# Feed-forward chunks of eight, eight and six gate units in place of six, eight and eight

**Profile.** The page is one execution under the profiler, slowest core; times in us unless marked ns, Lnnn a source line. Parts: engine busy times, 40 slices in busy tenths (PEclk is TensorE's granted clock), DMA queues, the critical chain, the costliest instruction groups (busy, mean ns, idle before and its releaser), DMA issues.

```text
span 1389.0 us, 26799 instructions
## 1 busy us (share of the span) xinstructions
PE 1347.2 (97%) x9672; PEld 1259.2 (91%) x9672; DVE 963.7 (69%) x1916; ACT 808.5 (58%) x1683; POOL 613.0 (44%) x450
## 2 busy tenths in 40 slices
PE   8999999999999999999999999988999999999997
PEld 7778888798999999999987888878999999999997
DVE  4355555567787777777865666665778777867776
ACT  5354444556655664566645777785566466546653
POOL 3412222154654674376662222212566366536653
PEclk9999999999999999999999999999999999999999
DMA  7324333131323233233322222211222333323332
GB/s 277 92 84 134 107 106 123 62 92 58 101 80 105 92 99 91 93 99 92 99 77 68 81 79 84 96 63 44 78 86 83 103 98 99 93 92 96 96 92 84
DMA packets 64417, 131.14 MB, mean 94 GB/s; under 512 B 7420, under 2 KB 15612, under 8 KB 64288
## 3 DMA queue, kind: packets, MB, share of 16 engines
q1 hardware_dynamic: 58912, 120.16, 27.4%
q10 hardware_dynamic: 5376, 9.29, 1.9%
HBM read 118.85 MB, written 10.57 MB: 93 GB/s over the span
## 4 chain that ended last, share of the span: by engine, by line
PE 88%; DVE 5%; ACT 3%; issue 2%; POOL 1%; DMA 1%; DVEq 1%; ACTq 0%
PE score L1200 30%; PE acc L861 21%; PE turned L1200 11%; PE out_ps L1200 11%; PE turned L984 3%; PE out_ps L1013 3%; PE acc L924 2%; PE score L946 2%; PE score L961 1%; ACT w_hi L1224 1%; DVE work_b L1744 1%; DVE work_c L1714 1%; PE out_ps L1024 1%; PE score L973 1%; DMA m_raw<-in_mem_t 1%
## 5 line engine op out<-in xcount | busy, mean ns | idle before, releaser
L765 POOL TENSOR_TENSOR d_lo<-d_raw,d_hi 128x512 fp32r<-128x512 f32 (+1 forms) x204 | 258.1, 1266 | 243.5 <-ACT d_hi L1452 243.4
L714 POOL TENSOR_TENSOR w_lo<-w_raw,w_hi 128x1024 fp32r<-128x1024 f32 x54 | 132.5, 2454 | 420.2 <-ACT w_hi L1224 420.0
L1915 DVE TENSOR_TENSOR d_lo<-acc,d_hi 128x512 fp32r<-128x512 f32 (+1 forms) x272 | 182.5, 671 | 82.6 <-ACT d_hi L1452 79.7
L1200 PE MATMUL score<-x_hi,d_hi 128*128 128x288 f32 x704 | 210.1, 298 | 6.2 <-issue 6.1
L1452 ACT ACTIVATE d_hi<-acc 128x512 fp32r<-128x512 f32 (+1 forms) x272 | 158.7, 583 | 90.7 <-PE turned L1200 33.5
L1200 PE MATMUL score<-x_lo,d_hi 128*128 128x288 f32 x704 | 208.5, 296 | 0.0
L1200 PE MATMUL score<-x_hi,d_lo 128*128 128x288 f32 x704 | 207.9, 295 | 0.0
L1452 ACT ACTIVATE d_hi<-d_raw 128x512 fp32r<-128x512 f32 (+1 forms) x204 | 125.5, 615 | 79.0 <-PE score L1200 45.2
L861 PE MATMUL acc<-xg_hi,w_hi 128*128 128x288 f32 x640 | 150.1, 316 | 0.0
L1200 PEld LDWEIGHTS score<-x_hi,d_hi 128*128 128x128 f32 x704 | 132.6, 188 | 7.2 <-issue 6.5
L861 PE MATMUL acc<-xg_hi,w_lo 128*128 128x288 f32 x640 | 137.2, 296 | 0.0
(11 more groups left out here) (234 smaller groups left out, 3638.1 us busy)
## 6 DMA issues: line engine op xcount, KB each, us to landing
d_raw<-in_w_gu SPq DMA_DIRECT2D x176, 256.0 KB, 2.8
w_raw<-in_w_in SPq DMA_DIRECT2D x40, 512.0 KB, 3.7
d_raw<-in_w_dn SPq DMA_DIRECT2D x64, 256.0 KB, 2.7
w_raw<-in_w_out SPq DMA_DIRECT2D x16, 512.0 KB, 3.8
d_raw<-in_w_dn SPq DMA_DIRECT2D x32, 192.0 KB, 2.4
out_k_o<-kb ACTq DMA_DIRECT2D x12, 288.0 KB, 2.1
out_v_o<-vf_z ACTq DMA_DIRECT2D x12, 288.0 KB, 2.6
kb<-in_ck SPq DMA_DIRECT2D x12, 256.0 KB, 2.7
```

What stands on the lines that cost most here:

```text
L714: pool.tensor_tensor(w_lo(s, par)[:, 0:cols], raw(s, par, cols), w_hi(s, par)[:, 0:cols].bitcast(F32), ALU.subtract).then_inc(wlo_made, 1)
L765: pool.tensor_tensor(d_lo[:, n % RING, 0:u.cols], weight(u, r), d_hi[:, n % RING, 0:u.cols].bitcast(F32), ALU.subtract).then_inc(plain_lo, 1)
L1200: mm = pe.matmul(bank, w, a[:, f, k, :], start=(k == 0 and i == 0 and r in (0, 1, 3)), stop=(k == u.kts - 1 and i == 2), skip_group_check= ...
L1915: dve.tensor_tensor(d_lo[:, n % RING, 0:u.cols], weight(u, r), d_hi[:, n % RING, 0:u.cols].bitcast(F32), ALU.subtract).then_inc(sum_lo, 1)
```

**Old kernel.**

| what | value |
|---|---|
| time, median of 3 (lowest, highest) | 1390.4 us (1390.07, 1390.82) |
| the profiled execution's own time | 1390.85 us |
| its span in the trace | 1389.0 us |
| TensorE busy | 1347.2 us, 97% |
| VectorE busy | 963.7 us, 69% |
| ScalarE busy | 808.5 us, 58% |
| GpSimd busy | 613.0 us, 44% |
| chain that ended last: TensorE, VectorE, ScalarE, GpSimd | 88%, 5%, 3%, 1% |
| the two largest lines of that chain | L1200 (feed-forward matmuls) 30% into score, L861 (projections) 21% |

**Task.**

```python
D_FF = -(-8 * D_MODEL // (3 * 256)) * 256          # 2816

def finish_layer(x, o_mix, qm, mk, mv, w_out, g_ffn, w_gate_up, w_down):
    ...
    x = x + o @ w_out
    gate, up = jnp.split(rmsnorm(x, g_ffn) @ w_gate_up, 2, axis=-1)
    return x + (jax.nn.silu(gate) * up) @ w_down
```

**Modification.** The lengths of a layer's three chunks and the first tile of each are set anew. A chunk of six has down products over three tiles, one of eight over four. The short down units so stand in the last chunk instead of the first; numbers of units, products, matmuls and transfers are those of before.

```diff
-CHUNKS = (6, 8, 8)
-CHUNK0 = (0, 6, 14)
+CHUNKS = (8, 8, 6)
+CHUNK0 = (0, 8, 16)
 OUT_PAIRS = KT // 2
 PRODUCTS = 7
 LAYER_UNITS = FT + len(CHUNKS) * OUT_PAIRS
```

**Outcome.** Change in run time: +0.34%.

The changed kernel takes 1395.15 us (median of 8 runs, 1394.13 to 1397.44); the kernel before, run beside it, takes 1390.61 us (8 runs, 1390.07 to 1391.81). The ratio is 1.0034, with a 95% interval of 1.0023 to 1.0044: slower by 4.5 us.

The account below looks back on a forecast made before the run. TensorE was taken to bound the feed-forward stretches. Stalls of 2.6 us in layer 0 and 2.3 in layer 1, less 0.4, gave 4.5 us more: 1394.9 us, between 1391.8 and 1398.5.

Parts of the forecast that it names:

- the credit: First chunk: its 1.1 us of idle TensorE may shrink by a few tenths in each layer, 0.4 us in sum.
- Layer 1: Last chunk's short down units: GpSimd's two squares delay the seventh product, 0.9 us in two units, 0.5 in another, 2.3 us.
- Layer 0: Last chunk's short down units: VectorE's 9.6 us of work against 8.4 gives stalls of 0.7, 1.7 and 0.2 us, 2.6 together.
- the fifth add behind a gained low half: Layer 0's short down units: a 1.03 us residual tile on VectorE stands ahead of the add the seventh product awaits.
- ScalarE's part: Layer 0's short down units: ScalarE's gains and squares delay the fifth low half besides; no separate size given.
- The strongest way to the other side: Engines run further ahead, waits hide the next unit's; only VectorE overflow of about 1.5 us left, near 1391.9 us; no chance given.

**Why the prediction was right.**

The main cause: the last chunk's down units carry other work, and down products over three tiles leave the other engines 8.4 us a unit for it in place of 11.2. A down unit is seven products; the seventh has to wait for its low half from GpSimd and for the unit's fifth add on VectorE, and both came late. The changed kernel took 1395.15 us, and 1390.46 us (the kernel before: 1390.63 in the same runs) once VectorE's gained low halves there were replaced by fills and GpSimd's sums of squares cut to 8 columns. With the short chunk in the middle, where none of this work stands, it took 1391.33 us, within noise of the kernel before.

- The total was forecast as 4.5 us and measured as 4.5 us, partly by luck: waits that were sized too large and a wait that was not forecast cancel. In the trace, the feed-forward stretch of layer 0, from its first matmul to its last, grew by 1.64 us (forecast 2.4, the waits less the credit), that of layer 1 by 2.02 (forecast 2.1), and the stretch of other work between them by 0.59, which was not forecast. Of this, 0.48 us is an effect of the change: the next layer's first norm waits for GpSimd's last sum of squares, and its four matmuls take 1.34 us from the start of the matmul ahead of them, against 0.86 before, with the short chunk in the middle, and with the low halves filled and the sums cut. The remaining 0.1 us is not shown to be one: the stretch lay between 291.92 and 293.95 us over the six kernels in which no low half was deferred, and at 293.95 in the one with the short chunk in the middle, which lost nothing.
- Layer 1: two sums of squares ahead of the seventh product's low half on GpSimd were forecast to end 7.1 us into a unit that wants the product at 7.2, with waits of 0.9 us in two units and 0.5 in another. The gaps before the seventh products were 0.45, 1.12 and 0.75 us from start to start, 0.32, 0.99 and 0.62 over TensorE's pace of one start in 0.133 us (the last stands ahead of two matmuls of the final norm that go before the product). With these sums cut to 8 columns the three waits vanished and the stretch fell by 2.08 us. The step was right, and the waits sum to 1.93 us in place of 2.3.
- Layer 0: waits of 0.7, 1.7 and 0.2 us were forecast in the second to fourth unit and 0.26, 1.55 and 0.49 over pace were measured (gaps of 0.39, 1.68 and 0.62). The place of the large one, the fifth add behind a gained low half, was right: with the low half out of the way 0.31 us of the 1.55 was left. Its size was partly luck: the low half was put at 1.03 us and took 1.32 there. Against that, adding up recorded durations overstates VectorE's queue, since operations follow one another faster (one recorded with 0.56 us at 682.84 is followed by the next at 683.31). That is a likely reason why the second unit's wait was sized too large; no run shows it. The fourth unit's wait was for GpSimd, which the forecast did not name in layer 0; it splits a weight slab (2.40 us) and sums squares there.
- ScalarE's part was forecast only as a delay besides. By elimination it is 0.31 us of the 1.55, which stayed when VectorE had nothing in that place, and the 0.26 in the second unit, where no low half stands ahead of the fifth add: that gap was 0.37 to 0.40 us in all six kernels with the short chunk last, whatever was moved, filled or cut. No run cut ScalarE's gains and squares themselves.
- The credit of 0.4 us, for less idle time of TensorE in the first chunk, came out in size: a gap of 0.33 us at the end of the first chunk's short units, 0.20 over pace, went in each layer. The wait for the last low halves at the passage from gate to down units fell there too, but it only moved: 0.48 us before a chunk of six and 0.28 before one of eight, it is 0.47 in the last place now. A wait of 0.27 us in layer 0's last chunk (0.43 over pace) went as well, which the forecast did not have.
- The strongest way to the other side, waits that hide one another, occurs in small: with VectorE's wait removed in layer 0, GpSimd's in the next unit rose from 0.33 to 0.54 us. It was too small to bring the time near 1391.9 us.

**What to carry to other kernels.**

Where an engine paces a stretch and others fill its gaps with extra work, compare each other engine's busy time with the length of a unit, and not with its share of the span: GpSimd is 44% busy over the span here and still made 2 us of TensorE's waiting, by standing with two sums ahead of one low half that was due. Shorten units only where nothing else is scheduled beside them. Work moved out of the way needs room where it goes: the low halves moved out of the down units cost the next layer's first product 2.2 us and made the kernel slower (1396.73 us).

**What the runs showed of the hardware.**

VectorE's gained low half (two inputs in SBUF) and GpSimd's operations lengthen each other. In the kernel before, the same low half took 0.81 us at 678.51 and 2.60 us at 703.49, the latter beside GpSimd's split of a weight slab, which took 2.93 us there and 2.41 with no low half beside it. GpSimd in the same place of the changed kernel's third unit, with the gained low half beside it, then with the fill (start, duration):

```profile
692.74 2.48 POOL L765 TENSOR_TENSOR d_lo<-d_raw,d_hi 128x384 fp32r<-128x384 f32 x2
695.18 1.95 POOL L723 TENSOR_TENSOR sumsq<-sumsq,work_c 128x576 f32<-128x576 f32 x1
```

```profile
692.38 1.98 POOL L765 TENSOR_TENSOR d_lo<-d_raw,d_hi 128x384 fp32r<-128x384 f32 x2
694.32 1.45 POOL L723 TENSOR_TENSOR sumsq<-sumsq,work_c 128x576 f32<-128x576 f32 x1
```

Each operation or pair lost 0.5 us beside the low half. The Trainium skill states, on the page "SBUF — State Buffer", section "SBUF: two separate sides", that a VectorE operation with two SBUF inputs and a GpSimd operation that reads SBUF contend for a shared pair of ports, and that the one that starts first holds it for the whole instruction. The trace agrees in that the longer operations on GpSimd in these units lie beside this VectorE operation or, at the passage from the gate units, beside its sums of inner values, which have two inputs in SBUF too; beside the fill and the sums and adds with one input in PSUM there are none. Who held the ports can't be read from it.
